# Weight sums as plain sums made by adding DMAs, and a down projection by plain products

### What does this kernel compute?

```python
def swiglu(x, w_gate, w_up, w_down):              # 1024 -> 2816 -> 1024
    return (jax.nn.silu(x @ w_gate) * (x @ w_up)) @ w_down
for layer in range(DEPTH):                        # 2
    x = x + 0.5 * swiglu(rmsnorm(x, ffn1_norm[layer]), ...)
    h = rmsnorm(x, mix_norm[layer])
    x = x + (even_mixer(h, ...) if layer % 2 == 0 else odd_mixer(h, ...))
    x = x + 0.5 * swiglu(rmsnorm(x, ffn2_norm[layer]), ...)
```

### What was edited?

The signs of the sums are turned, so that the weight sums are T3 = B22 + B12, T2 = T3 + B11, T4 = B21 + T2, T1 = B11 + B12. T3, T4 and T1 are made by DMAs that GpSimd issues and that add to what lies in `raw`; GpSimd itself adds only T2. B12 is not loaded any more; it is read from memory for both sums. `raw` has six places instead of eight. The order of the products becomes P1, P3, P2, P7, P6, P4, P5; sums of x are made by VectorE once per feed-forward instead of GpSimd. The down projection is done by plain products, in two chunks of 10 and 12 tiles; the hidden tiles are split once (`h_hi`, `h_lo`) straight from PSUM. The turned signs are taken back by a negated `rcol` (`rneg`).

```diff
-    UNITS = [("U", 0), ("U", 1), ("U", 2), ("D", 0), ("U", 3), ("U", 4), ("D", 1), ("D", 2)]
-    BLOCKS, CHUNKS_D = 5, 3
+    UNITS = [("U", 0), ("U", 1), ("U", 2), ("D", 0), ("U", 3), ("U", 4), ("D", 1)]
+    BLOCKS, CHUNKS_D = 5, 2
-    ORDER = ("P1", "P3", "P2", "P6", "P7", "P5", "P4")
+    ORDER = ("P1", "P3", "P2", "P7", "P6", "P4", "P5")
...
+    CHUNK_TILES = {0: [20, 0, 2, 4, 6], 1: [8, 10, 12, 14, 16, 18]}
...
 GpSimd
-                    for name, kp in SUMS[:6]:
-                        weight_sum(f, q, name, kp)
...
+            def block_sums(f, q, i):
+                u = block_no(f, i)
+                pair_a, pair_b, pair_c = raw_pair(f, q)
+                def place(pair, kp):
+                    return raw[:, 2 * pair + kp, :]
+                def split(p, kp):
+                    pool.wait_ge(wlo_ready, piece_of(f, q, p, kp) + 1)
+                def from_b12(pair, kp):
+                    return pool.dma_start(place(pair, kp).rearrange("p (k n) -> p k n", n=N), quadrant(f, i, "B12", kp),
+                                          accum_op=ALU.add)
+                for kp in range(2):
+                    split("P3", kp)
+                    from_b12(pair_b, kp).then_inc(t3_landed[kp], 16)
+                for kp in range(2):
+                    split("P7", kp)
+                    pool.tensor_tensor(place(pair_b, kp), place(pair_b, kp), place(pair_a, kp), ALU.add).then_inc(t2_ready, 1)
+                for kp in range(2):
+                    pool.wait_ge(t2_ready, 2 * u + kp + 1)
+                    pool.dma_start(place(pair_c, kp), place(pair_b, kp), accum_op=ALU.add).then_inc(t4_landed[kp], 16)
+                for kp in range(2):
+                    from_b12(pair_a, kp).then_inc(t1_landed[kp], 16)
 ScalarE, split_hi
-                if one.summed:
-                    act.wait_ge(t_ready, one.summed)
+                if one.kind == "load":
+                    act.wait_ge(w_arrived[one.slot], one.count)
+                elif one.kind == "T2":
+                    act.wait_ge(t2_ready, one.count)
                 else:
-                    act.wait_ge(w_arrived[one.slot], one.arrived)
+                    act.wait_ge({"T1": t1_landed, "T3": t3_landed, "T4": t4_landed}[one.kind][one.half], one.count)
 VectorE
+            def hidden(f, i, j):
+                dve.wait_ge(hhi_ready, tile_no(f, i, j) + 1)
+                place = (PLACE_T if i is None else PLACE_U[i]) + j
+                dve.tensor_tensor(h_lo[:, place, :], bank[6 + j % 2][:, :], raws(h_hi[:, place, :]), ALU.subtract)\
+                    .then_inc(hlo_ready, 1)
 TensorE, in place of seven_products for "D"
+            def chunk(f, q, i):
+                n, block, last_place = UNIT_AT[f][q], UNITS[q - 1][1], CHUNK_PLACES[i][-1]
...
+                for j in range(2):
+                    to = column_banks(f, i, j)
+                    for m, place in enumerate(CHUNK_PLACES[i]):
...
+                        pe.wait_ge(wlo_ready, n + 1)
+                        wh, wl = columns(w_hi, n), columns(w_lo, n)
+                        for tbs in ((0, 1), (2, 3)):
...
+                            for k2 in range(2):
+                                for tb in tbs:
+                                    ts = slice(tb * P, (tb + 1) * P)
+                                    last = product(bank[to[tb]][:, :], (h_hi[:, place + k2, ts], h_lo[:, place + k2, ts]),
+                                                   (wh[:, k2, :], wl[:, k2, :]), m == 0 and k2 == 0,
+                                                   place == last_place and k2 == 1)
```

More of the change, by code:

```diff
@@ L20 @@
     slot: int
-    size: int
-    arrived: int
-    summed: int
+    kind: str
+    count: int
+    half: int
+    after: int
+    after_t4: int
 def trunk(nc, t_in, out):
@@ L92, in mixer_pieces @@
         for i in range(count):
-            slot = (len(pieces) - MIX["even" if name in ("A", "qk", "v", "out") else "odd"]) % 4
-            loaded[slot] += 16
-            pieces.append(Piece(slot, 2 * N, loaded[slot], 0))
+            load((len(pieces) - MIX["even" if name in ("A", "qk", "v", "out") else "odd"]) % 4)
     for f in range(len(FFNS)):
@@ L99, in trunk @@
         for i in range(4):
-            loaded[i] += 32
-            pieces.append(Piece(i, 2 * N, loaded[i], 0))
+            load(2 * ((FIRST_PAIR[f] + i // 2) % 3) + i % 2, 2)
         UNIT_AT.append([])
@@ L104, in trunk @@
             UNIT_AT[f].append(len(pieces))
[L105 to L109, removed]
+            if kind == "D":
+                a, b, c = raw_pair(f, q - 1)
+                for n in range(2 * len(CHUNK_TILES[i])):
+                    load(2 * (b, c, a)[n // 2 % 3] + n % 2)
+                continue
+            u = BLOCKS * f + i
             for p in ORDER:
@@ L112, in trunk @@
                     name = OF_PAIR[p]
-                    made = 0 if name[0] == "B" else 8 * (8 * f + q) + SUMS.index((name, kp)) + 1
-                    pieces.append(Piece(raw_slot(q, name, kp), tiles[kp] * N, 0 if made else ARRIVED[f, q, name, kp], made))
+                    slot = 2 * raw_pair(f, q)[HOME[name]] + kp
+                    if name[0] == "B":
+                        load(slot)
+                    else:
+                        pieces.append(Piece(slot, name, 2 * u + kp + 1 if name == "T2" else 16 * (u + 1), kp, 0, 0))
+                        last_in[slot] = len(pieces)
+                        if name == "T2":
+                            t4_in[slot] = u + 1
         if f == 0:
@@ L126, in piece_of, with role, column_banks @@
         return UNIT_AT[f][q] + 2 * ORDER.index(p) + kp
[L128 to L147, removed]
+    PAIRS_OF = {0: ((4, 5), (2, 3), (0, 1)), 1: ((0, 1), (2, 3), (4, 5)),
+                2: ((4, 5), (2, 3), (0, 1)), 3: ((0, 1), (2, 3), (4, 5))}
+    ROLES = {("U", 0): "cab", ("U", 1): "bac", ("U", 2): "cab", ("U", 3): "acb", ("U", 4): "bca"}
+    COLUMNS = {0: ("ba", "cb"), 1: ("ac", "ba")}
+    TAIL_BANKS = {f: PAIRS_OF[f][0] + ((6, 7) if f == 2 else PAIRS_OF[f][1]) for f in range(4)}
+    def role(f, q, r):
+        return PAIRS_OF[f]["abc".index(ROLES[UNITS[q]]["ZAB".index(r)])]
+    def column_banks(f, i, j):
+        first, second = (PAIRS_OF[f]["abc".index(c)] for c in COLUMNS[i][j])
+        return first + second
+    TURN_BANK = {0: (0, 1, 6, 7, 0, 1, 6, 7), 1: (6, 7, 0, 1, 2, 3, 4, 5), 2: (0, 1, 2, 3, 4, 5, 6, 7),
+                 3: (4, 5, 6, 7, 2, 3, 0, 1), 4: (6, 7, 0, 1, 2, 3, 4, 5), 5: (0, 1, 2, 3, 4, 5, 6, 7)}
+    FULL0 = {0: 0, 2: KD, 3: 2 * KD, 5: 3 * KD}
     base = -(-nc.sbuf_base // 64) * 64
@@ L212, in trunk @@
     ssq = own("ssq", [P, 2, TB])
-    ms, ms_log, ms_rough, ms_corr, rcol, eps_col = (
-        own(name, [P, TB]) for name in ("ms", "ms_log", "ms_rough", "ms_corr", "rcol", "eps_col"))
+    ms, ms_log, ms_rough, ms_corr, rcol, rneg, eps_col = (
+        own(name, [P, TB]) for name in ("ms", "ms_log", "ms_rough", "ms_corr", "rcol", "rneg", "eps_col"))
     neg_max = own("neg_max", [P, HEADS * TB])
@@ L344, in columns @@
     def columns(tensor, n):
-        return tensor[:, stage(n), 0:pieces[n].size].rearrange("p (k n) -> p k n", n=N)
+        return tensor[:, stage(n), :].rearrange("p (k n) -> p k n", n=N)
     def rows_of(tensor, n):
         return tensor[:, stage(n), :].rearrange("p (k n) -> p k n", n=P)
[L353 to L360, removed]
@@ L400, in trunk @@
         vec_arrived, conv_arrived, wf_arrived = sem("vec_arrived"), sem("conv_arrived"), sem("wf_arrived")
-        w_arrived = [sem(f"w_arrived{i}") for i in range(8)]
+        w_arrived = [sem(f"w_arrived{i}") for i in range(6)]
         consts_ready, sel_ready, vec_turned, vec_ready = (
@@ L458, in _, with place_free @@
         def _(sp):
+            def place_free(n):
+                one = pieces[n]
+                if one.after:
+                    sp.wait_ge(wlo_ready, one.after)
+                if one.after_t4:
+                    sp.wait_ge(t4_landed[one.slot % 2], 16 * one.after_t4)
             def tail_piece(f, i):
@@ L561, in _ @@
                     load_vectors()
-                for q in range(len(UNITS)):
-                    for name in LOADS:
-                        for kp in range(2):
-                            quadrant(f, q, name, kp)
+                for q, (kind, i) in enumerate(UNITS):
+                    if kind == "U":
+                        block_pieces(f, q, i)
+                    else:
+                        chunk_pieces(f, q, i)
                 if f == 0:
-                    first = MIX["even"]
@@ L583, in _ @@
                     for i, (half, k) in enumerate(ODD_OUT):
-                        mixer_piece(MIX["y_out"] + i, first, out_columns(w["od_w_out"], half, k), N)
-            def send(i, j, b):
-                sp.dma_start(out[0].rearrange("(t p) d -> p t d", p=P)[:, 2 * i + b, j * N:(j + 1) * N], x_block(i, j, b))\
-                    .then_inc(out_sent, 16)
-            done = 2 * CHUNKS_D * len(FFNS)
```

(207 more changed lines are left out.)

816 lines of the change are left out of this document (265 added, 551 removed).

### What did one profiled run look like?

How to read it: one execution, slowest core, us unless ns; L and a number is a source line. 1 busy time by engine, 2 the same in 40 slices (tenths; PEclk the granted TensorE clock), 3 DMA queues, 4 the chain that set the end, 5 groups by cost and what they waited for, 6 DMA issues and landing times.

```text
span 2098.0 us, 21776 instructions
## 1 busy us (share of the span) xinstructions
PE 1840.2 (88%) x8001; PEld 1466.4 (70%) x8001; DVE 1713.3 (82%) x1366; ACT 1031.4 (49%) x1453; POOL 1201.5 (57%) x512
## 2 busy tenths in 40 slices
PE   7888987899999888888889889887999988879877
PEld 6676776678667766766677667666788767767755
DVE  5978989988855979988978889889765377898898
ACT  5545445457764544445455454454422345545543
POOL 4667658718852657667735566677112064574685
PEclk9988999899999999998999999999999999999988
DMA  5222231132123222222132222221333313324211
GB/s 163 81 80 81 81 109 62 55 106 82 51 61 101 81 80 81 80 81 81 60 121 81 80 81 81 90 70 61 102 100 100 101 51 93 99 65 124 92 53 48
DMA packets 128085, 175.61 MB, mean 84 GB/s; under 512 B 6944, under 2 KB 58348, under 8 KB 127980
## 3 DMA queue, kind: packets, MB, share of 16 engines
q1 hardware_dynamic: 127948, 174.22, 27.0%
q10 hardware_dynamic: 32, 0.01, 0.0%
HBM read 172.10 MB, written 2.10 MB: 83 GB/s over the span
## 4 chain that ended last, share of the span: by engine, by line
PE 52%; DVE 26%; issue 13%; POOL 5%; ACT 4%; DMA 0%; DVEq 0%; SPq 0%; ACTq 0%; POOLq 0%
PE bank L1846 17%; PE bank L1847 16%; PE bank L1848 16%; DVE w_lo L1310 10%; DVE q L1416 3%; DVE q L1423 3%; DVE d_lo L1400 3%; POOL raw L693 1%; PE bank L1957 1%; DVE s_lo L1392 1%; POOL ds L716 1%; DVE c L1409 1%; ACT w_hi L861 1%; POOL h_t L714 1%; ACT d_hi L987 1%
## 5 line engine op out<-in xcount | busy, mean ns | idle before, releaser
L1310 DVE TENSOR_TENSOR w_lo<-raw,w_hi 128x1024 fp32r<-128x1024 f32 (+1 forms) x524 | 965.7, 1852 | 210.0 <-ACT w_hi L861 208.5
L861 ACT ACTIVATE w_hi<-raw 128x1024 fp32r<-128x1024 f32 (+1 forms) x524 | 542.1, 1036 | 770.7 <-PE bank L1848 742.4
L1846 PE MATMUL bank<-w_hi,d_hi 128*128 128x512 f32 x616 | 267.1, 434 | 134.4 <-DVE w_lo L1310 63.6
L1846 PE MATMUL bank<-w_hi,xg_hi 128*128 128x512 f32 x800 | 323.0, 404 | 29.9 <-DVE w_lo L1310 26.1
L686 POOL TENSOR_TENSOR raw<-raw 128x1024 f32<-128x1024 f32 x64 | 176.7, 2762 | 297.8 <-DVE w_lo L1310 297.8
L1847 PE MATMUL bank<-w_lo,xg_hi 128*128 128x512 f32 x800 | 317.3, 397 | 0.0
L1848 PE MATMUL bank<-w_hi,xg_lo 128*128 128x512 f32 x800 | 317.0, 396 | 0.0
L1846 PE MATMUL bank<-w_hi,s_hi 128*128 128x512 f32 x480 | 200.8, 418 | 76.6 <-DVE w_lo L1310 66.4
L1847 PE MATMUL bank<-w_lo,d_hi 128*128 128x512 f32 x616 | 258.7, 420 | 0.0
L1848 PE MATMUL bank<-w_hi,d_lo 128*128 128x512 f32 x616 | 258.1, 419 | 0.0
L1846 PEld LDWEIGHTS bank<-w_hi,d_hi 128*128 128x128 f32 x616 | 127.2, 207 | 183.9 <-issue 124.4
(11 more groups left out here) (237 smaller groups left out, 3029.3 us busy)
## 6 DMA issues: line engine op xcount, KB each, us to landing
raw<-in_ffn_w_gate SPq DMA_DIRECT2D x80, 512.0 KB, 3.6
raw<-in_ffn_w_up SPq DMA_DIRECT2D x80, 512.0 KB, 3.8
raw<-in_ffn_w_down SPq DMA_DIRECT2D x80, 512.0 KB, 3.8
raw<-in_od_w_in SPq DMA_DIRECT2D x24, 512.0 KB, 3.7
raw<-in_ev_w_in SPq DMA_DIRECT2D x20, 512.0 KB, 3.8
raw<-in_ffn_w_gate SPq DMA_DIRECT2D x16, 256.0 KB, 2.9
raw<-in_ffn_w_up SPq DMA_DIRECT2D x16, 256.0 KB, 3.4
raw<-in_ffn_w_down SPq DMA_DIRECT2D x16, 256.0 KB, 2.6
```

Source lines behind the costliest of these rows:

```text
L861: act.activation(w_hi[:, stage(n), 0:one.size], raw[:, one.slot, 0:one.size], ACT.Copy).then_inc(whi_ready, 1)
L1310: dve.tensor_tensor(w_lo[:, stage(n), 0:one.size], raw[:, one.slot, 0:one.size], raws(w_hi[:, stage(n), 0:one.size]), ALU.subtract).then_i ...
L1846: pe.matmul(dst, a[0], b[0], start=start, stop=False, skip_group_check=more)
```

### How long did it take before?

| | us |
|---|---|
| median of 3 runs | 2099.36 |
| the profiled execution | 2099.84 |
| its span | 2098.0 |
| TensorE (PE) busy | 1840.2 (88%) |
| VectorE (DVE) busy | 1713.3 (82%) |
| ScalarE (ACT) busy | 1031.4 (49%) |
| GpSimd (POOL) busy | 1201.5 (57%) |

### Faster or slower?

New time over old: 0.9046, so faster.

The changed kernel took 1898.54 us (median of 4 runs, 1893.71 to 1899.1) against 2098.39 us for the kernel before beside it: ratio 0.9046, 95% interval 0.9022 to 0.9070, some 200 us less.

The account below looks back on a forecast made before the run. TensorE was taken to wait for VectorE's splits, slowed beside GpSimd's sums. 220 us gained by a fed TensorE, less 100 for adding DMAs and 10 at chunk seams, gave 110 us less: 1990 us, range 1890 to 2110.

Parts of the forecast that it names:

- What bounds the old kernel: Feed-forwards: TensorE waits for splits; VectorE makes 113 low parts at 1908 ns each, and GpSimd's sums take about 3.2 us each.
- beside an idle GpSimd: VectorE's low parts in a feed-forward: 1348 ns each when GpSimd is idle, against 1908 ns.
- 32 of GpSimd's weight sums: Blocks of a feed-forward: the change takes away 32 GpSimd sums less 10.
- A fed TensorE: Feed-forward: 1464 matmuls at 0.225 us make 329 us, about 335 with transposes, against 390; 220 us gained in four.
- the 390 us: Old kernel: one feed-forward stands from about 1100 to 1490 us and holds 1398 matmuls of products.
- The price of the adding DMAs: Hidden blocks: three of four sums come by adding DMAs, which give back 100 us in all.
- a lower clock or a late sum: Hidden blocks: a lower clock after the wait or a late T1 loses as much again as the 3 us wait.
- the 3 + 3 us: Each of 20 blocks: about 3 us lost waiting for P4's sum, and as much again by lower clock or late T1.
- 7.6 us forecast: Adding DMA of 512 KB: lands after 7.6 us, estimated as twice a plain load's 3.8 us.
- The seams of the chunks: Down projection: some 10 us more lost at the seams of the chunks.

### Why was the prediction right in its direction and short in its size?

Forecast were 1990 us, range 1890 to 2110, faster; measured 1898.5 us. The main cause of the gain: GpSimd's weight sums slowed VectorE's instructions on two SBUF tiles by 2 to 4 times (a split 3.4 us instead of 1.21 us, a product of 512 columns 2.8 instead of 0.68 us), and VectorE, then without a gap, held up TensorE. With fills that read nothing in place of all these sums, in the old kernel, GpSimd about as busy and its signals no earlier, the time fell from 2098.6 to 1873.6 us, and TensorE's waits for the low parts from 156.1 to 28.8 us. The change takes away all of these sums in the down projection and three of four in the hidden blocks.

**What bounds the old kernel.** The prediction said that TensorE waits for splits made slow beside GpSimd's sums. That was right. Its price for a split "beside an idle GpSimd", 1348 ns, was a mean with some contention in it: GpSimd was busy for 15.6 of those 120 us, and 3 of the 21 splits took 2.0 to 2.3 us; alone a split takes 1.21 to 1.23 us. It also counted 32 of GpSimd's weight sums in the blocks of a feed-forward, where five blocks with four sums in two halves make 40; the count enters no term of the sum.

**A fed TensorE.** The prediction took a feed-forward to be 390 us before and 335 us if fed, a gain of 220 us in four. Both sizes were too small. Cut at the first split of the tail and at the first of the mixer behind it, the third feed-forward was 417.5 us before: the 390 us, from 1100 to 1490 us, leave out 21.2 us of the tail and 6.3 us at the end, though the matmuls of both were counted in. With the adds left out of the changed kernel the same stretch was 353.1 us, TensorE busy for 348.2 of it. The 1464 matmuls of products are 329 us of that; the 120 transposes and what else is not a product took some 19 us and not 6, and for 5 us TensorE waited. So the base was 27.5 us too short and the fed time 18 us too short, errors that partly cancel. What is left is 64 us in place of 55, 258 in four if the others are like it.

**The price of the adding DMAs.** Forecast were 100 us, half of it as waits and half by a lower clock or a late sum (the 3 + 3 us that it gives for each of 20 blocks would make 120). Measured were 65 us: 1898.5 against 1833.2 us with nothing added for the three sums (and B12 not read, so the traffic of these transfers is in the 65 us). The transfers were about as slow as estimated (7.6 us forecast; 9.3 from memory and 6.5 SBUF to SBUF measured). What reached TensorE was less, and its waits came by a path that the prediction did not name: the split that waits for the DMA holds back the copies behind it on ScalarE that empty TensorE's banks in PSUM, 44.7 us of waits on TensorE. The other 20 us are in TensorE's own work, as forecast in kind: the same matmuls kept it busy for 1814.0 us with the adding DMAs and 1794.0 us without, at a clock over the third feed-forward of 0.98 and 1.00.

**The seams of the chunks.** Forecast were 10 us lost where the chunks of the down projection meet the blocks. None showed in the third feed-forward: TensorE was busy for all of 50.4 and 63.1 us in the two new chunks.

**Sum.** 220 - 100 - 10 = 110 us forecast; by the third feed-forward 4 x (417.5 - 353.1) - 65 = 193 us, against 200 measured. All three terms erred to the same side, by 38, 35 and 10 us.

**Where the 200 us come from, by part.** The runs give only estimates for this. In the old kernel the chunks' weight sums, left out alone, cost 162 us (1937.9 us without them) and the blocks' 132 us (1966.6 us without them). The two need not add up: with fills in place of both, 225 us were gone and not 294, and how much of the difference is late signals is open. The plain down projection adds 264 matmuls, by 0.225 us each 59 us, and the adding DMAs cost 65 us. That makes 162 + 132 - 59 - 65 = 170 us if the two add up, and 225 - 59 - 65 = 101 us if they give 225 together. The rest, 30 to 99 us, is not separated by a run; the fewer part and weight splits lie there (the old kernel without most splits of the chunks' other factor took 60 us less).

**The adding DMAs are not the source of the gain.** With GpSimd's own adds in their place the changed kernel took 1848.7 us, 50 us less than with them (B12 not loaded, two of three sums over one place, so this is the favourable end). These three adds cost 15.5 us there; T2, which stays on GpSimd in all of these kernels, is not in that price. In the old kernel all four cost 132 us. The timelines suggest why: in the new order most of GpSimd's adds fall where VectorE has slack, in the old one they fell on the start of a unit, when VectorE also closes the block before. But VectorE has less to do in the changed kernel in other ways too, and whether the order alone, with the old sums otherwise, would bring this was not tried.

The SBUF — State Buffer page of the Trainium skill, section "Who interferes with whom", says that a VectorE instruction with two SBUF inputs contends with a GpSimd instruction that reads SBUF, and not with one that only writes it, and that one with at most one SBUF input, outside the 2-port modes, does not. The runs agree on all three: a split took 3.4 us beside a sum against 1.21 us alone and 1.22 us beside fills, and an instruction with one input from PSUM 0.68 us beside a sum. The same section says that DMA never contends with a compute engine; the splits took 1365 ns on average in the kernel with the adding DMAs, and 1365 ns with nothing added, so this agrees too.

### What carries over to other kernels?

Look at the duration of one VectorE instruction with two SBUF inputs when GpSimd works and when it doesn't; where they differ by 2 to 4 times and VectorE has no gaps, GpSimd's help is paid for by the engine that it was to relieve. Move such work to where VectorE has slack, or let VectorE's second input come from PSUM, before looking for another engine. An algorithm with fewer products is dearer than plain ones when its sums run on the engine pair that feeds TensorE: in the down projection here, seven products in place of eight saved 59 us of matmuls (an estimate, 264 of 0.225 us) and cost 162 us in weight sums alone. In the hidden blocks the seven products stayed, and there three sums on GpSimd cost 15.5 us in the changed kernel. A DMA that takes over a sum costs where an in-order engine waits for it with other work queued behind.

### What did the runs show of the hardware that was not expected?

- An adding DMA of 512 KB landed after 9.3 us from memory and after 6.5 us SBUF to SBUF, in median. The plain loads of the same kernel took 4.4 us for the gate columns and 8.4 us for the up columns, which took 4.3 us with the adding DMAs left out. The issue of an adding DMA alone kept GpSimd busy for 1.67 and 1.04 us.
- A 128 x 512 product of two SBUF tiles took 0.68 us alone and up to 2.88 us beside a sum of GpSimd, a 128 x 1024 split 1.21 and up to 3.42 us. The loss does not go by their size: they ended 0.54 to 0.56 us and 1.07 to 1.09 us after the sum beside which they began, as if they had waited for its end.
- Four sums on GpSimd in each block cost 132 us in the old kernel, and three of them 15.5 us in the changed one, although splits of 2.1 to 2.9 us beside them were seen there as well. How much of this is the order of the products is not shown.
